# Two-layer hybrid encoder on eight cores: a norm's multiplications reordered, three mixer pieces put ahead of the first outputs, the second half's mixer started four groups later

### Which function is being tuned?

```python
def rms_norm(x, g):
    y = x * lax.rsqrt(jnp.mean(x * x, axis=-1, keepdims=True) + RMS_EPS)
    return y * g
...
h = x                                         # (8, 2048, 1024) float32
for layer in range(2):
    hn = rms_norm(h, norm_mix_pre[layer])
    m = even_mixer(...) if layer % 2 == 0 else odd_mixer(...)
    h = h + rms_norm(m, norm_mix_post[layer])
    f = swiglu(rms_norm(h, norm_ffn_pre[layer]), w_gate[layer], w_up[layer], w_down[layer])
    h = h + rms_norm(f, norm_ffn_post[layer])
```

### What was edited?

In `post2` VectorE first multiplies the block by the norm's weights, in place in PSUM, once the square is done; then one operation multiplies by 1/rms and adds the residual. Three of the pieces that stood behind the first outputs are put ahead of them: an input projection with its convolution ("xa0 cv0"), one for the gated convolution ("cg0"), and the gate matmuls with their tanh of the group before ("ri1 th1"). The second half's mixer is strung over slots 4 to 50 instead of 0 to 50.

```diff
         outs = self.blocks([("o", 0, 0, b) for b in range(4)])
         pieces = [piece for turn in turns for piece in turn]
+        for _ in range(3):
+            pieces.pop(0)()
         for _ in outs:
             pieces.pop(0)()
             pieces.pop(0)()
...
-        self.beside((0, 0), second + rest, [(self.run(pieces), len(pieces), 0, 50)], stop=50)
+        self.beside((0, 0), second + rest, [(self.run(pieces), len(pieces), 4, 50)], stop=50)
...
                     dve.wait_ge(f"c_gain{it.post}", loaded_gains[it.post])
+                    dve.wait_ge("ssq", it.sq1)
+                    e.tensor_tensor(out=pair(it.pair), in0=pair(it.pair), in1=GAIN[:, it.post, :],
+                                    op=ALU.mult).then_inc(sems["mn"], 1)
+                    dve.wait_ge("mn", it.mv)
                     dve.wait_ge("rstd", it.rs1)
-                    e.scalar_tensor_tensor(out=pair(it.pair), in0=pair(it.pair), scalar=STAT[:, it.st1, 2:3],
-                                           in1=GAIN[:, it.post, :], op0=ALU.mult, op1=ALU.mult).then_inc(sems["mn"], 1)
-                    dve.wait_ge("mn", it.mv)
                     dve.wait_ge(it.loaded[0], it.loaded[1])
-                    e.tensor_tensor(out=hst(it.slot), in0=hst(it.slot), in1=pair(it.pair),
-                                    op=ALU.add).then_inc(sems["hres"], 1)
+                    e.scalar_tensor_tensor(out=hst(it.slot), in0=pair(it.pair), scalar=STAT[:, it.st1, 2:3],
+                                           in1=hst(it.slot), op0=ALU.mult, op1=ALU.add).then_inc(sems["hres"], 1)
```

### What does the profiler show before the change?

How to read it: one execution, slowest core, us unless ns; L and a number is a source line. 1 busy time by engine, 2 the same in 40 slices (tenths; PEclk the granted TensorE clock), 3 DMA queues, 4 the chain that set the end, 5 groups by cost and what they waited for, 6 DMA issues and landing times.

```text
span 1386.2 us, 18759 instructions; the slowest of 8 cores (1377.0 to 1386.2 us)
## 1 busy us (share of the span) xinstructions
PE 1315.9 (95%) x6448; PEld 605.1 (44%) x6448; DVE 598.2 (43%) x842; ACT 512.3 (37%) x766; POOL 217.4 (16%) x492
## 2 busy tenths in 40 slices
PE   3977899999999999999999999999999999999997
PEld 2433444444444444444444444444444444444443
DVE  4877655666554345432354344432354222111122
ACT  4656863777843323222133323222133201111110
POOL 3112211100122112011022112011022002000000
PEclk9998999999999999999999999999999999999999
DMA  9999949654589329935558428935458439953042
GB/s 210 194 170 204 205 120 183 111 100 64 91 214 202 115 106 162 166 68 92 99 141 206 133 104 155 161 69 92 92 152 194 125 106 166 173 89 60 8 114 92
DMA packets 50925, 183.89 MB, mean 133 GB/s; under 512 B 5904, under 2 KB 6032, under 8 KB 50576
## 3 DMA queue, kind: packets, MB, share of 16 engines
q0 software_dynamic: 28368, 102.38, 45.3%
q1 hardware_dynamic: 22320, 80.26, 17.4%
q10 hardware_dynamic: 144, 0.05, 0.0%
HBM read 251.48 MB, written 33.55 MB: 206 GB/s over the span
## 4 chain that ended last, share of the span: by engine, by line
PE 85%; DVE 4%; issue 3%; DMA 3%; ACT 3%; POOL 1%; DVEq 0%; POOLq 0%; ACTq 0%; SPq 0%
PE psum L850 41%; PE psum L915 22%; PE psum L859 11%; PE psum L903 7%; DMA wring<-w_sc 2%; PE psum L883 2%; PE psum L925 2%; DMA WORK<-x 1%; DVE WORKB L1097 1%; DVE psum L1083 1%; POOL STAT L1249 1%; DVE A L1122 0%; POOL wring L1271 0%; DVE WORK L1087 0%; PE psum L893 0%
## 5 line engine op out<-in xcount | busy, mean ns | idle before, releaser
L850 PE MATMUL psum<-XN,wring 128*128 128x512 bf16 x2816 | 638.4, 380 | 8.9 <-DVE A L1103 5.2
L850 PEld LDWEIGHTS psum<-XN,wring 128*128 128x128 bf16 x2816 | 274.5, 98 | 337.6 <-issue 16.8
L915 PE MATMUL psum<-wring,A 128*128 128x512 bf16 x1408 | 307.3, 379 | 0.0
L1103 DVE TENSOR_TENSOR A<-A,psum 128x512 bf16<-128x512 bf16 x176 | 120.2, 685 | 296.0 <-PE psum L850 286.1
L859 PE MATMUL psum<-XN,wring 128*128 128x512 bf16 x896 | 220.3, 394 | 8.5 <-DMA wring<-w_sc 4.5
L963 ACT ACTIVATE A<-psum 128x512 bf16<-128x512 f32 x176 | 105.0, 597 | 324.5 <-PE psum L850 324.2
L1083 DVE SCALAR_TENSOR_TENSOR psum<-psum,STAT,GAIN 128x1024 f32<-128x1024 f32 x64 | 82.7, 1292 | 299.1 <-POOL STAT L1249 299.1
L915 PEld LDWEIGHTS psum<-wring,A 128*128 128x128 bf16 x1408 | 137.1, 98 | 162.1
L944 ACT ACTIVATE WORKB<-psum 128x1024 bf16<-128x1024 f32 x64 | 65.5, 1023 | 334.7 <-PE psum L915 253.8
L859 PEld LDWEIGHTS psum<-XN,wring 128*128 128x128 bf16 x896 | 88.1, 101 | 119.3 <-issue 25.2
L903 PE MATMUL psum<-wring,Y 128*128 128x512 bf16 x512 | 119.7, 388 | 10.7 <-DVE Y L1150 8.4
(11 more groups left out here) (116 smaller groups left out, 613.6 us busy)
## 6 DMA issues: line engine op xcount, KB each, us to landing
wring<-w_gu POOLq DMA_DIRECT2D x88, 512.0 KB, 16.3
hbuf<-WORK SPq DMA_DIRECT2D x48, 512.0 KB, 3.5
WORK<-hbuf SPq DMA_DIRECT2D x48, 512.0 KB, 5.2
wring<-w_dn POOLq DMA_DIRECT2D x44, 512.0 KB, 7.1
WORK<-x SPq DMA_DIRECT2D x32, 512.0 KB, 8.9
wring<-w_outs POOLq DMA_DIRECT2D x20, 512.0 KB, 7.1
wring<-w_sc POOLq DMA_DIRECT2D x12, 768.0 KB, 23.8
out<-WORK SPq DMA_DIRECT2D x16, 512.0 KB, 3.1
```

Of the source, the lines that this page charges most:

```text
L850: ins = e.matmul(ps(s.bank), lhsT=W[:, c, s.up * P:(s.up + 1) * P], rhs=XN[s.half][:, c, toks(s.tile)], start=(c == 0), stop=(c == KC - 1))
L915: ins = e.matmul(ps(it.pair + q), lhsT=A[:, c, blk(it.b)], rhs=W[:, c % 2, q * NT:(q + 1) * NT], start=(c == 0), stop=(c == HC - 1))
L1103: e.tensor_tensor(out=a, in0=a, in1=ps(s.bank), op=ALU.mult).then_inc(sems["up"], 1)
```

### How long did it take before?

| what | value |
|---|---|
| time, median of 3 runs | 1384.99 us (1384.36 to 1386.15) |
| profiled execution's own time | 1387.77 us |
| its span (slowest core, core 4) | 1386.2 us |
| TensorE matmul busy | 1315.9 us, 95% |
| VectorE, ScalarE, GpSimd busy | 598.2, 512.3, 217.4 us |
| granted TensorE clock, mean of core 4 | 0.985 |
| chain that ended last: TensorE's share | 85% |

### Did it help?

The kernel now needs 0.59% less time.

The kernel takes 1376.80 us (median; 1376.37 to 1377.49) where the one before took 1385.12 us beside it: a ratio of 0.9941, 95% interval 0.9929 to 0.9953, or 8.3 us less. In the profiled executions the spans of the eight cores were 1377.0 to 1386.2 us before and are 1370.5 to 1375.3 us now. In some executions, whatever the kernel, the cores of one die or of both show a lower granted clock and the time is 4 to 17% longer; the ratios leave these out, the times are medians that count them (without them the norm alone has 1378.31 us and not 1378.84).

A forecast was written before the change was run, and what follows sets the result against it. The prediction took TensorE to bound the kernel, so only its idle moments could give time back. From 1385 us it took 4 us for the norm and 2 us for the pieces, giving 1379 us, range 1372 to 1386.

The forecast's parts named there:

- 4 us from the norm: Reordered norm's chains: 1.1 last block, 1.1 outputs ending near 207 us, 0.9 and 0.9 for two waits, summing to 4 us.
- 2 us from the pieces: Before the first output: some 4 us of work moved into TensorE's 6.36 us idle time, counted as 2 us gained.
- 1.1 us less: In each norm chain: the weights' product runs during GpSimd's 1/rms, one operation follows instead of two, saving 1.1 us.
- hidden under matmuls: Everywhere except the listed places, the norm's shorter chain was said to be hidden under matmuls.
- the last block: Chain behind the last block: the norm's estimated 1.1 us counts in full.
- the outputs near 207 us: Behind the outputs ending near 207 us, the same chain holds the next stage: 1.1 us counted once more.
- two waits of 0.86 us: The 0.86 us wait of 527 us and a like one later, both removed: 0.9 us each.
- a landing near 93.2 us: Gated-convolution weights for the second moved projection, issued at 60.30 us, take 32.9 us to land, so TensorE waits.
- the first output end some 6 us later: TensorE waits for the transfer instead; the first output ends some 6 us later than before, with the pieces done.
- The later mixer: nothing forecast: The mixer's four groups: TensorE is full from 216 to 366 us, the mixer ends at the same slot, nothing counted.

### Why the prediction came out on the right side, and which terms were off

**The main cause is the reordered norm.** Changed alone it took the kernel to 1378.84 us from 1385.89 us, a ratio of 0.9947 where the whole change has 0.9941. Without the norm, the moved pieces and the later mixer together left 1385.27 us, so on top of those two the norm is worth the same 0.0053 of the time. The forecast was 1379 us with 4 us from the norm and 2 us from the pieces; 1376.8 us was measured. The direction was right, and so was the shorter chain from the square to the add (4.95 us before, 3.98 after, where 1.1 us less was estimated). Where it shows was not: of the 4 us about 1 came at a place that the forecast had counted, and about 5 us more came at places that it had called hidden under matmuls. The 2 us for the pieces were not there. That the sum came near is in part luck: one term was 3 us too small, the other 2 us too large.

**The norm: 4 us forecast, about 7 measured.** The forecast listed four places at which the shorter chain shows: the last block, the outputs near 207 us, and two waits of 0.86 us. Compare TensorE's timeline on core 0 of the kernel before (L903 is the output projection, L925 the transposes, L850 gate and up, L1087 the norm's add, L1103 the gate times the up product):

```profile
195.69 3.61 PE L903 MATMUL psum<-wring,Y 128*128 128x512 bf16 x16 [1.11 <-DVE WORK L1087]
...
212.49 0.61 PE L925 MATMUL psum<-IDENT,WORKB 128*128 128x128 bf16 x8 [1.93 <-ACT XN L958]
...
389.34 3.40 PE L903 MATMUL psum<-wring,Y 128*128 128x512 bf16 x15 [1.40 <-DVE WORK L1087]
...
429.44 7.07 PE L850 MATMUL psum<-XN,wring 128*128 128x512 bf16 x32 [1.66 <-DVE A L1103]
...
520.81 3.61 PE L850 MATMUL psum<-XN,wring 128*128 128x512 bf16 x16 [0.86 <-DVE WORK L1087]
...
527.39 1.89 PE L850 MATMUL psum<-XN,wring 128*128 128x512 bf16 x8 [0.79 <-DVE A L1103]
...
742.40 7.07 PE L850 MATMUL psum<-XN,wring 128*128 128x512 bf16 x32 [1.37 <-DVE A L1103]
...
833.77 3.61 PE L850 MATMUL psum<-XN,wring 128*128 128x512 bf16 x16 [0.86 <-DVE WORK L1087]
...
1054.41 7.07 PE L850 MATMUL psum<-XN,wring 128*128 128x512 bf16 x32 [1.37 <-DVE A L1103]
...
1144.24 150.34 PE L850 MATMUL psum<-XN,wring 128*128 128x512 bf16 x674 [2.00 <-DVE WORK L1087]
```

With the norm alone the same core waits, in this order: 0; 0.95; 1.54; 0.68; 0 followed by 1.78; 0.38; 0 followed by a new 0.72; 0.39; and 0.93 us. The sum of the differences is 1.11 + 0.98 - 0.14 + 0.98 - 0.13 + 0.99 + 0.14 + 0.98 + 1.07 = 6.0 us. The median core's span fell by 6.3 us (1380.5 to 1374.2 us). Core 0's own fell by only 4.3 us (1380.0 to 1375.7): its fifth output, ahead of the first of these places, already started 2.2 us later than before, and a wait of 0.85 us for the mixer's weights near 221 us was new.

Of the four places forecast, the one near 212 us gave its 1 us. The two waits of 0.86 us vanished and came back as a wait for the next product, net nothing. The last block gave nothing in the span (see the last section). What carried the gain are three places named after the up product (`DVE A L1103`), one more of 2.00 us behind the norm's add, and the one near 196 us, which seven of the eight cores have.

The place of 2.00 us gave more than its wait on four cores. Behind it the granted clock of core 0 was 0.50 from 1145 to 1147 us, the lower of the clock's two levels (1.2 GHz), and the gate and up projections in the last row above took 150.34 us. With the norm alone TensorE was idle 0.93 us there, the clock stayed at 1.00 on all cores, and they took 148.65 us. Cores 2, 4 and 7 show the same low stretch before; on the other four cores the same wait of 2.00 us left the clock at 1.00.

The three places were in the profile, under a name that hides the norm. On core 5 before the change, these rows lie ahead of the wait of 1.37 us near 1053 us (L944 is ScalarE's square, L1083 and L1087 the old norm, L1097 the next one, L1103 two up products):

```profile
1046.12 1.02 ACT L944 ACTIVATE WORKB<-psum 128x1024 bf16<-128x1024 f32 x1 [2.86 <-PE psum L903]
...
1048.40 1.29 DVE L1083 SCALAR_TENSOR_TENSOR psum<-psum,STAT,GAIN 128x1024 f32<-128x1024 f32 x1 [2.89 <-POOL STAT L1249]
...
1049.86 1.22 DVE L1087 TENSOR_TENSOR WORK<-WORK,psum 128x1024 f32<-128x1024 f32 x1 [0.17 <-DVE psum L1083]
...
1051.00 1.28 DVE L1097 SCALAR_TENSOR_TENSOR WORKB<-WORK,STAT,GAIN 128x1024 bf16<-128x1024 f32 x1
...
1052.20 1.28 DVE L1103 TENSOR_TENSOR A<-A,psum 128x512 bf16<-128x512 bf16 x2
1053.02 5.34 PE L850 MATMUL psum<-XN,wring 128*128 128x512 bf16 x24 [1.37 <-DVE A L1103]
```

and with the norm alone, at the same point of the program (L1083 and L1088 are the new norm, L1098 the next one, L1104 the up products):

```profile
1041.77 1.02 ACT L944 ACTIVATE WORKB<-psum 128x1024 bf16<-128x1024 f32 x1 [2.86 <-PE psum L903]
...
1042.99 1.23 DVE L1083 TENSOR_TENSOR psum<-psum,GAIN 128x1024 f32<-128x1024 f32 x1 [2.81 <-ACT WORKB L944]
...
1044.47 1.28 DVE L1088 SCALAR_TENSOR_TENSOR WORK<-psum,STAT,WORK 128x1024 f32<-128x1024 f32 x1 [0.24 <-DVE psum L1083]
...
1045.67 1.27 DVE L1098 SCALAR_TENSOR_TENSOR WORKB<-WORK,STAT,GAIN 128x1024 bf16<-128x1024 f32 x1
...
1046.86 1.28 DVE L1104 TENSOR_TENSOR A<-A,psum 128x512 bf16<-128x512 bf16 x2
1047.68 5.55 PE L850 MATMUL psum<-XN,wring 128*128 128x512 bf16 x25 [0.38 <-DVE A L1104]
```

In both, VectorE runs these operations in the program's order. Before, it stood still until GpSimd's 1/rms was there, and the up products, whose banks TensorE wanted, stood behind the norm. With the product by the weights started right behind the square, the up products start 5.09 us behind the start of the square and not 6.08, 1 us earlier, and TensorE's wait falls from 1.37 to 0.38 us. The Trainium skill, "TensorE: Matmul & The Clock Gate", section "Architectural detail: the array is 16× 32×32, not 1× 128×128", says that VectorE's and ScalarE's queues are strictly first in, first out; the order of these rows agrees, and it is why a wait named after an up product could be the norm's.

**The pieces: 2 us forecast, none measured.** The forecast had TensorE wait for the moved convolution projection's weights, with a landing near 93.2 us as before, and the first output end some 6 us later, with 2 us gained in all. The step that failed is that the weights' order would stay. The program issues weights by first use, so moving the pieces moved their weights ahead: the convolution's went out at 33.57 us instead of 60.30 us, TensorE waited 4.0 us for a bank instead, and the first output ended 3 us later than before (95.0 against 91.9 us on the median core). The price came 110 us later. In the new order two feed-forward units were placed over output weights, which are in use until the last output of the first half, near 201 us; they were issued at 201.57 and 203.26 us on core 5 (before, the same two went out at 162.7 and 181.5 us on that core), and TensorE waited 4.8 to 6.2 us on all cores, the first matmuls after that at the lower of the clock's two levels (eight took 3.57 us, elsewhere 1.89). With the weights put back in their old order that wait was gone, but the moved pieces' two landings then held TensorE 2.16 and 5.49 us on core 2 before the first output, much as the forecast had said, and the first output ended 9 us later than before (101.2 us on the median core). That kernel took 1378.60 us, no better than the 1378.17 us of the new norm and the later mixer without the pieces. Either way waits for weights took back what the moved matmuls filled. In the kernel before, core 4's DMA share is 1.02 or more from 23 to 143 us, which fits the late landings of the old order; that it is their cause, and what another order would do, was not tested.

**The later mixer: nothing forecast, and by itself nothing clear measured** (1378.17 us with it beside the new norm, 1378.84 us without). Beside the pieces it matters, and that the forecast did not have: with the new norm and the pieces but the mixer started at its old slot the kernel took 1385.20 us, as if the norm had not been changed. One reason seen is the same order of weights: the mixer's first weights stand behind the two late feed-forward units, and TensorE waited another 1.4 to 2.4 us for them. With the old order the early mixer cost about 1 us (1379.68 against 1378.60 us), within the noise. Of the 6.6 us between the early and the later mixer beside the pieces, waits that only the early one has name 2.7 us; the rest shows as idle time of other stretches and as a lower granted clock, and why those differ stays open.

### What carries over to other kernels?

A wait that is named after a short operation on an in-order engine can belong to what stood ahead of it in that queue, as the up product's waits of 1.37 us here were the norm's. So when a chain gets shorter, count every place where the other engine waits for that queue and not only those that carry the chain's own line. Where a program orders its transfers by first use, moving work forward also moves weights, and the bill can turn up far behind the place that was edited; look at the order of issues before the times. When three edits come together, take each out in turn: here one was nearly the whole gain, and a second undid it unless the third came with it.

### What did the runs show of the hardware that was not expected?

The last block's chain is 1.0 us shorter with the new norm, and the last store is issued that much sooner after the last matmul, but the span did not get shorter by it. From the start of the last down projection to the end of the span core 0 took 85.58 us before (1294.42 to 1380.0), 85.60 us with the norm alone (1290.10 to 1375.7) and 85.43 us with the whole change (1287.37 to 1372.8). The last store lands 2.6 to 2.9 us after its issue in all three, and 1.6 us, 2.4 us and 2.5 us before the span ends, so it does not end it.

What ends last is GpSimd's closing instruction, a DRAIN at the line that closes the program (`with nc.Block()`). The profile's chain leaves it out, since it is not counted as work. On core 0 it runs from 1372.29 to 1379.82 us before, from 1367.97 to 1375.51 us with the norm alone and from 1365.24 to 1372.60 us with the whole change. In every kernel and on every core it takes 7.37 to 7.53 us, begins 1.73 us after the last matmul's end, as GpSimd's last 1/rms begins, and ends 0.23 us before the span does. The new norm does not change when GpSimd can compute that 1/rms, and so the 1.1 us forecast for the last block could not show. Why the DRAIN takes that long no run shows.
